# Sums of squares at the ends of five sub-layers: two ones-matmuls per token half in place of three

## The chip, the cores and the metric

The kernel runs on one core of one Trainium2 chip. The metric is the device time of one execution in microseconds (us), lower is better. TensorE (PE) does matmuls, VectorE (DVE) elementwise arithmetic, ScalarE (ACT) activations and copies with scaling; GpSimd (POOL) does little here, and SyncE (SP) issues the weight transfers.

## The reference

A trunk of two macaron layers over 272 tokens (16 meta tokens and 256 of input) with 1024 features. Each layer is three sub-layers, and every sub-layer is wrapped in an RMS norm before and one after:

```python
f = swiglu(rms_norm(h, g[0]), ...);  h = h + 0.5 * rms_norm(f, g[1])
m = mixer(rms_norm(h, g[2]));        h = h + rms_norm(m, g[3])
f = swiglu(rms_norm(h, g[4]), ...);  h = h + 0.5 * rms_norm(f, g[5])
```

`rms_norm(x, g) = x * rsqrt(mean(x*x) + 1e-6) * g`, the mean being over the 1024 features. The mixer of layer 0 is stick-breaking attention, that of layer 1 sliding-window attention. SwiGLU has 2816 hidden features. All is float32.

## The kernel before

The activations lie transposed: features on the 128 partitions, eight feature tiles (`KT` = 8) of 272 tokens. A weight is streamed in 1 MB panels by SP; ScalarE rounds each to `w_hi`, VectorE forms the rest `w_lo = raw - w_hi`, and every product is made of three matmuls (`w_lo*y_hi`, `w_hi*y_hi`, `w_hi*y_lo`, function `three`, lines 1222 to 1224). The six sub-layers u = 0 to 5 are ffn, sb, ffn, ffn, swa, ffn. The last one ends in code of its own; the five others end in the stretch that matters here, and there the engines run programs written out by hand, joined by semaphores.

At such an end TensorE finishes the eight output tiles f[0] to f[7] one after the other. ScalarE squares them from PSUM into `sq` as they come: tiles 0 and 1 together and 2 and 3 together (line 784), 4, 5 and 6 singly (line 792), and tile 7 in two token halves (line 797), each counted by semaphore `f_sq`. The halves (`token_halves`) are 136 tokens each in u = 0 to 3 and 128 in u = 4. VectorE adds part of the squares: it folds 2:4 onto 0:2 (L1148), adds the epsilon term to tile 0 (L1153 in an ffn, L1156 otherwise), folds 4:6 onto 0:2 (L1161), then tile 1 onto tile 0 (L1164). Each of these waits for the one before it through `f_acc`. Then it copies f[6] and f[7] out of PSUM (L1168).

TensorE sums over the partitions and over what is left of the tiles with matmuls whose weights are all ones (`post_sums`). For each token half it takes `sq[6]` (L1659), `sq[0]` (L1663) and `sq[7]` (L1665) into one accumulator. These are float32 matmuls, and each shows as two passes in the trace. The first matmul of the first half also counts `panel_done`, which frees the slot of the last weight panel. After the two halves two matmuls with no use for their result (`IDLE`, L1669) follow.

From a half's sum, ScalarE makes the norm factor by Ln (L804) and Exp (L807), half after half. VectorE then makes the new y_hi[0] for each half with L1176 and L1180, and with the second half's L1180 TensorE may begin the next sub-layer (L1287). VectorE goes on with L1184 and L1186 for y_lo[0] and with the update of x tile by tile (L1197, L1204), from which ScalarE makes y_hi[1] and the others (L567). Every engine takes its instructions in program order.

Of the kernel before, what the change touches and what calls it, by code (L numbers as in the profile page):

```python
# [30 lines left out]
L = META + SEQ  # L31
# [88 lines left out]
ALU = mybir.AluOpType  # L120
# [39 lines left out]
def out_tile(ps, t, d):  # L160

    if t.kind == "swa":
        bank, half = SW_OUT[d]
        return ps[:, bank, 256 * half:256 * half + 256]
    return ps[:, bank_out(t)[d], t.t_out:L]
# [12 lines left out]
def stays(t, d):  # L178

    return t.kind == "swa" and d < 4  # L180


def token_halves(t):

    mid = (t.t_out + L) // 2
    return (t.t_out, mid), (mid, L)
# [5 lines left out]
def bank_half(t):  # L192

    return (2, 3) if t.kind == "swa" else (bank_out(t)[2], bank_out(t)[1])


def bank_idle(t):

    return 4 if t.kind == "swa" else bank_out(t)[3]


def first_col(t, i):

    return META if t.kind == "swa" and i >= 2 else t.t_in
# [2 lines left out]
HEAD = 3  # L207

IDLE = 2

TOK_BANK, X_BANK = 4, 0

# [6 lines left out]
def build(nc, first_in, x_in, gains_in, sinks_in, row_in, panels_in, const_in, out):  # L219
    ctx = ExitStack()  # L220
    with ctx:
        def sb(name, shape, dt=F32):
            return ctx.enter_context(nc.sbuf_tensor(name, shape, dt))

        def sem(name):
            return ctx.enter_context(nc.semaphore(name))

        ps = ctx.enter_context(nc.psum_tensor("ps", [P, 8, 512], F32))
# [10 lines left out]
        sq = sb("sq", [P, KT, L])  # L239
# [97 lines left out]
        def cst(name, rows=P, a=0, b=None):  # L337
            lo, hi = CONST[name]
            return const[0:rows, lo + a:(hi if b is None else lo + b)]
# [23 lines left out]
        f_sq = sem("f_sq")  # L363
        f_saved = sem("f_saved")
        f_saved2 = sem("f_saved2")
        f_acc = sem("f_acc")
# [448 lines left out]
        def _(v):  # L815
# [68 lines left out]
            for t in SUBS:  # L884
                if t.kind == "ffn":
                    base = pairs_before[t.u]
                    t0 = t.t_in
# [218 lines left out]
                if t.u == 5:  # L1106
# [12 lines left out]
                    def result(n):  # L1119
# [25 lines left out]
                k, t0 = t.u, t.t_out  # L1145
# [1 line left out]
                v.wait_ge(f_sq, 7 * k + 2)  # L1147
                nc.vector.tensor_tensor(sq[:, 0:2, t0:L], sq[:, 0:2, t0:L], sq[:, 2:4, t0:L],  # L1148
                                        ALU.add).then_inc(f_acc, 1)
                v.wait_ge(f_acc, 4 * k + 1)  # L1150

                if t.kind == "ffn":
                    nc.vector.scalar_tensor_tensor(out=sq[:, 0, t0:L], in0=eps_ms[:, t0:L], scalar=float(KT),  # L1153
# [1 line left out]
                else:  # L1155
                    nc.vector.tensor_scalar(sq[:, 0, t0:L], sq[:, 0, t0:L], KT * EPS, None,  # L1156
                                            ALU.add).then_inc(f_acc, 1)
                v.wait_ge(f_acc, 4 * k + 2)

                v.wait_ge(f_sq, 7 * k + 4)  # L1160
                nc.vector.tensor_tensor(sq[:, 0:2, t0:L], sq[:, 0:2, t0:L], sq[:, 4:6, t0:L],  # L1161
                                        ALU.add).then_inc(f_acc, 1)
                v.wait_ge(f_acc, 4 * k + 3)
                nc.vector.tensor_tensor(sq[:, 0, t0:L], sq[:, 0, t0:L], sq[:, 1, t0:L], ALU.add).then_inc(f_acc, 1)  # L1164
                for d in range(6, 8):

                    v.wait_ge(f_sq, 7 * k + (5 if d == 6 else 7))
                    nc.vector.tensor_copy(fT[:, d, t0:L], out_tile(ps, t, d)).then_inc(f_saved2, 1)  # L1168
# [4 lines left out]
                for i, (c0, c1) in enumerate(token_halves(t)):  # L1173
# [5 lines left out]
                    c0 = max(c0, tn)  # L1179
# [38 lines left out]
        def _(pe):  # L1218
            def three(dst, slot, col, yh, yl, first, last, shared=False):

                pc = slice(col, col + P)
                nc.tensor.matmul(dst, w_lo[:, slot, pc], yh, start=first, stop=False, skip_group_check=shared)  # L1222
                nc.tensor.matmul(dst, w_hi[:, slot, pc], yh, start=False, stop=False, skip_group_check=shared)  # L1223
                return nc.tensor.matmul(dst, w_hi[:, slot, pc], yl, start=False, stop=last, skip_group_check=shared)  # L1224


            for t in SUBS:
                t0 = t.t_in
# [42 lines left out]
                for k in range(KT if t.u else 0):  # L1271
                    if k == KT - 1:
# [3 lines left out]
                                         start=True, stop=True).then_inc(pre_sum, 1)  # L1276
                    pe.wait_ge(yh_ready, KT * t.u + k + 1)
                    if k < KT - 1:
                        for i in range(head):
# [3 lines left out]
                            c0 = first_col(t, i)  # L1283
                            for c in range(2):
# [3 lines left out]
                                                 start=(k == 0), stop=False)  # L1288
                                nc.tensor.matmul(dst, w_hi[:, g % SLOTS, pc], y_hi[:, k, c0:L],  # L1289
                                                 start=False, stop=False)  # L1290
                        pe.wait_ge(yl_ready, KT * t.u + k + 1)
                        for i in range(head):
                            g, c0 = t.g0 + i, first_col(t, i)
# [4 lines left out]
                    else:  # L1298
                        pe.wait_ge(yl_ready, KT * t.u + k + 1)
                        for i in range(head):  # L1300
                            g, c0 = t.g0 + i, first_col(t, i)
                            for c in range(2):
                                mm = three(ps[:, BANK_IN[i][c], c0:L], g % SLOTS, 256 * k + P * c,
                                           y_hi[:, k, c0:L], y_lo[:, k, c0:L], False, True)
# [19 lines left out]
                if t.u == 0:  # L1324
# [3 lines left out]
                                     start=True, stop=True).then_inc(pre_sum, 1)  # L1328
# [4 lines left out]
                if t.kind == "sb":  # L1333
# [81 lines left out]
                    def out_column(d, js, first, last):  # L1415

                        for j in js:
                            g = t.g_out + j
                            for c in range(2):
                                mm = three(ps[:, bank_out(t)[d], 0:L], g % SLOTS, D * c + P * d, o_hi[:, 2 * j + c, :],  # L1420
                                           o_lo[:, 2 * j + c, :], first and j == 0 and c == 0, last and c == 1)
                        return mm
# [3 lines left out]
                    for st in range(SB_TILES + SB_FILL):  # L1426
                        if st < SB_TILES:
                            in_tile(st)
                        else:
                            d = st - SB_TILES  # L1430
# [6 lines left out]
                        for g in range(GROUPS):  # L1437
                            k = st - SB_AT[g]
# [149 lines left out]
                if t.u == 5:  # L1588
                    def token_three(n, slot, c, hh, hl, first, last):

                        at = D * c + 512 * (n % 2)
                        dst, cols = ps[:, TOK_BANK + n, :], slice(META + P * (n // 2), META + P * (n // 2) + P)
                        nc.tensor.matmul(dst, hh[:, cols], w_lo[:, slot, at:at + 512], start=first, stop=False)  # L1593
                        nc.tensor.matmul(dst, hh[:, cols], w_hi[:, slot, at:at + 512], start=False, stop=False)  # L1594
                        return nc.tensor.matmul(dst, hl[:, cols], w_hi[:, slot, at:at + 512], start=False, stop=last)  # L1595
# [16 lines left out]
                    for n in range(4):  # L1612
                        for j in range(4):
                            mm = nc.tensor.transpose(ps[:, X_BANK + n, P * j:P * j + P],
                                                     xT[:, 4 * (n % 2) + j, META + P * (n // 2):META + P * (n // 2) + P],
                                                     cst("ident"))
# [3 lines left out]
                    i = t.n_out - 1  # L1620
# [3 lines left out]
                    for n in range(4):  # L1624
                        for c in range(2):
                            mm = token_three(n, g % SLOTS, c, h_hi[:, 2 * i + c, :], h_lo[:, 2 * i + c, :], False, c == 1)
                        mm.then_inc(tok_done, 1)
                    break
                t0 = t.t_out

                def out_panel(i, it, first=False, last=False):
                    g = t.g_out + i
                    pe.wait_ge(lo_ready, 2 * g + 2 + 8 * it)

                    pe.wait_ge(hl_ready, pairs_before[t.u] + i + 1 + 4 * it)
                    for d in range(KT):
                        if first and d % 2 == 0:

                            pe.wait_ge((gate_ready, h_ready)[d // 2 % 2], pairs_before[t.u] + 10 + d // 4)
                        for c in range(2):  # L1640
                            mm = three(ps[:, bank_out(t)[d], t0:L], g % SLOTS, D * c + P * d,
                                       h_hi[:, 2 * i + c + 8 * it, t0:L], h_lo[:, 2 * i + c + 8 * it, t0:L],
                                       first and c == 0, last and c == 1)
                        if last:
                            mm.then_inc(f_done, 1)
                    if last:
                        post_sums()
                    else:
                        mm.then_inc(panel_done, 1)

                def post_sums():


                    if not stays(t, 0):
                        pe.wait_ge(f_saved, 3 * t.u + 2)
                    for i, (c0, c1) in enumerate(token_halves(t)):
                        bank = bank_half(t)[i]
                        pe.wait_ge(f_sq, 7 * t.u + 5)
                        mm = nc.tensor.matmul(ps[:, bank, c0:c1], cst("ones"), sq[:, 6, c0:c1], start=True, stop=False)  # L1659
                        if i == 0:  # L1660
                            mm.then_inc(panel_done, 1)
                        pe.wait_ge(f_acc, 4 * t.u + 4)
                        nc.tensor.matmul(ps[:, bank, c0:c1], cst("ones"), sq[:, 0, c0:c1], start=False, stop=False)  # L1663
                        pe.wait_ge(f_sq, 7 * t.u + 6 + i)
                        nc.tensor.matmul(ps[:, bank, c0:c1], cst("ones"), sq[:, 7, c0:c1],  # L1665
                                         start=False, stop=True).then_inc(post_sum, 1)
                    if t.u < 5:
                        for _ in range(IDLE):
                            nc.tensor.matmul(ps[:, bank_idle(t), t0:L], cst("ones"), sq[:, 0, t0:L], start=True, stop=True)  # L1669

                if t.kind == "sb":
                    pe.wait_ge(d_ready, PAIRS)
                    for j in range(t.n_out - 1):
                        for d in range(SB_FILL, KT):
                            if j == 0 and d >= KT - 2:
                                pe.wait_ge(ol_ready, d + 1)
                            mm = out_column(d, [j], True, False)
# [109 lines left out]
```

## Time and profile before

| what | value |
|---|---|
| three runs | 1038.04, 1038.10, 1039.09 us; median 1038.1 |
| profiled execution: span from first to last instruction | 1036.6 us; no other time is given for it |
| median of the runs less that span | 1.5 us |
| PE, PEld, DVE, ACT busy | 99%, 96%, 62%, 50% |
| mean granted TensorE clock | 0.999 |

A row of the timeline gives the start in us from the beginning of the span, then the duration in us, engine, line, operation, tiles and shapes, and in brackets the idle time before it with what ended it. PEld is the load of a matmul's stationary operand, which runs ahead of the matmul. The ends of matmuls are modelled, so starts are the safer numbers. Neighbouring instructions of one line are merged, with their number behind an x.

### The profile page before, as it was taken

Reading aid. Unit: us, or ns where it says so; the run is one execution under the profiler, and the core shown is the slowest. Engines: PE = TensorE matmul, PEld = TensorE weight load, DVE = VectorE, ACT = ScalarE, POOL = GpSimd, SP = SyncE. Lnnn points to the kernel's source line nnn. Section 1 sums busy time; section 2 is a strip of 40 time slices with the busy share of each in tenths; the row PEclk is TensorE's granted clock in tenths of the full one; section 3 lists DMA queues with packets and bytes.
Section 4 is the critical chain, followed back from the end, with each engine's and each line's share of the span. In section 5 each row is a group of like instructions: output and inputs, shape, how many; then the busy total and the mean of one; then the engine's idle time right before and its main releaser. Section 6 shows DMA issues by size and latency. Waiting matters only on the chain.

```text
span 1036.6 us, 19946 instructions
## 1 busy us (share of the span) xinstructions
PE 1024.9 (99%) x8028; PEld 994.0 (96%) x8028; DVE 641.2 (62%) x893; ACT 517.6 (50%) x740; POOL 16.7 (2%) x28
## 2 busy tenths in 40 slices
PE   9999999999999999999999999999999999999997
PEld 8999999999999999999999999999998899999886
DVE  6765553478775876554447755543589777765533
ACT  5643443446675564434345544443447755544433
POOL 0000000000000000000000000000023000000000
PEclk9999999999999999999999999999999999999999
DMA  8665555514333266445542755445513335655451
GB/s 328 218 228 167 187 174 166 183 58 148 138 127 118 82 208 236 164 164 186 178 163 82 239 174 191 166 167 183 179 41 123 121 125 194 233 181 198 168 183 41
DMA packets 24533, 171.26 MB, mean 165 GB/s; under 512 B 2976, under 2 KB 2976, under 8 KB 4384
## 3 DMA queue, kind: packets, MB, share of 16 engines
q1 hardware_dynamic: 24048, 169.49, 47.4%
q8 instruction: 41, 0.67, 0.3%
q10 hardware_dynamic: 432, 1.00, 0.2%
q14 instruction: 12, 0.10, 0.0%
HBM read 169.43 MB, written 1.05 MB: 164 GB/s over the span
## 4 chain that ended last, share of the span: by engine, by line
PE 95%; DVE 2%; ACT 2%; DMA 0%; issue 0%; DVEq 0%; POOL 0%; SPq 0%; ACTq 0%; POOLq 0%
PE ps L1222 25%; PE ps L1224 25%; PE ps L1223 25%; PE ps L1287 2%; PE ps L1296 2%; PE ps L1289 2%; PE ps L1594 2%; PE ps L1595 2%; PE ps L1593 2%; PE ps L1353 1%; PE ps L1408 1%; PE ps L1527 1%; PE ps L1499 1%; PE ps L1235 1%; DMA raw<-in_panels_dram 0%; PE ps L1515 0%
## 5 line engine op out<-in xcount | busy, mean ns | idle before, releaser
L553 ACT CAST w_hi<-raw 128x1024 fp32r<-128x1024 f32 x312 | 312.7, 1047 | 393.7 <-PE ps L1224 299.4
L821 DVE TENSOR_TENSOR w_lo<-raw,w_hi 128x1024 fp32r<-128x1024 f32 x312 | 370.2, 1225 | 191.0 <-ACT w_hi L553 190.5
L1222 PE MATMUL ps<-y_hi,w_lo 128*128 128x272 f32 (+1 forms) x1454 | 420.8, 289 | 0.1
L1224 PE MATMUL ps<-y_lo,w_hi 128*128 128x272 f32 (+1 forms) x1454 | 417.8, 287 | 0.0
L1223 PE MATMUL ps<-y_hi,w_hi 128*128 128x272 f32 (+1 forms) x1454 | 416.2, 286 | 0.0
L1222 PEld LDWEIGHTS ps<-y_hi,w_lo 128*128 128x128 f32 x1454 | 273.9, 188 | 1.9 <-issue 1.1
L1223 PEld LDWEIGHTS ps<-y_hi,w_hi 128*128 128x128 f32 x1454 | 273.9, 188 | 0.3
L1224 PEld LDWEIGHTS ps<-y_lo,w_hi 128*128 128x128 f32 x1454 | 274.0, 188 | 0.0
L1222 PE MATMUL ps<-h_hi,w_lo 128*128 (+1 forms) x528 | 152.1, 288 | 0.0
L1223 PE MATMUL ps<-h_hi,w_hi 128*128 (+1 forms) x528 | 152.0, 288 | 0.0
L1224 PE MATMUL ps<-h_lo,w_hi 128*128 (+1 forms) x528 | 151.3, 286 | 0.0
L1223 PEld LDWEIGHTS ps<-h_hi,w_hi 128*128 128x128 f32 x528 | 99.4, 188 | 0.0
L1222 PEld LDWEIGHTS ps<-h_hi,w_lo 128*128 128x128 f32 x528 | 99.4, 188 | 0.0
L1224 PEld LDWEIGHTS ps<-h_lo,w_hi 128*128 128x128 f32 x528 | 99.4, 188 | 0.0
L899 DVE TENSOR_TENSOR hid<-act,ps 128x544 f32<-128x544 f32 (+1 forms) x44 | 31.2, 710 | 70.3 <-PE ps L1224 70.3
L894 DVE TENSOR_TENSOR act<-ps,rms_inv 128x544 f32<-128x544 f32 (+1 forms) x44 | 31.5, 716 | 55.7 <-PE ps L1224 50.3
L1287 PE MATMUL ps<-y_hi,w_lo 128*128 128x272 f32 (+1 forms) x210 | 54.3, 291 | 3.4 <-DVE y_hi L1180 2.8
L1289 PE MATMUL ps<-y_hi,w_hi 128*128 128x272 f32 (+1 forms) x210 | 53.2, 286 | 0.0
L1287 PEld LDWEIGHTS ps<-y_hi,w_lo 128*128 128x128 f32 x210 | 39.5, 188 | 6.5 <-DVE y_hi L1180 4.9
L1289 PEld LDWEIGHTS ps<-y_hi,w_hi 128*128 128x128 f32 x210 | 39.5, 188 | 0.0
L567 ACT ACTIVATE y_hi<-xT,gains 128x272 fp32r<-128x272 f32 (+1 forms) x35 | 18.2, 521 | 35.1 <-DVE xT L1204 35.1
L1594 PE MATMUL ps<-w_hi,h_hi 128*128 128x512 f32 x88 | 34.7, 395 | 0.0
(192 smaller groups left out, 1051.4 us busy)
## 6 DMA issues: line engine op xcount, KB each, us to landing
raw<-in_panels_dram SPq DMA_DIRECT2D x156, 1024.0 KB, 4.9
first<-in_first_dram SPq DMA_DIRECT2D x3, 784.0 KB, 6.8
xT<-in_x_dram SPq DMA_DIRECT2D x1, 1088.0 KB, 13.4
out_dram<-fT SPq DMA_DIRECT2D x4, 256.0 KB, 2.0
const<-in_const_dram ACTq DMA_DIRECT2D x1, 920.0 KB, 10.2
first<-in_first_dram SPq DMA_DIRECT2D x2, 392.0 KB, 3.6
gain_row<-in_row_dram SPq DMA_DIRECT2D x1, 512.0 KB, 5.5
gains<-in_gains_dram ACTq DMA_DIRECT2D x1, 48.0 KB, 3.6
```

Of the source, the lines that this page charges most:

```text
L553: nc.scalar.copy(w_hi[:, g % SLOTS, part], raw_part(g, part)).then_inc(hi_ready, 1)
L821: nc.vector.tensor_tensor(w_lo[:, g % SLOTS, part], raw_part(g, part), w_hi[:, g % SLOTS, part].bitcast(F32), ALU.subtract).then_inc(lo_re ...
L894: nc.vector.tensor_tensor(act[:, j % 2, :, t0:L], ps[:, b0:b0 + 2, t0:L], spread(rms_inv, 2, t0), ALU.mult).then_inc(gate_ready, 1)
L899: nc.vector.tensor_tensor(hid[:, j % 2, :, t0:L], act[:, j % 2, :, t0:L], ps[:, b0:b0 + 2, t0:L], ALU.mult).then_inc(h_ready, 1)
L1222: nc.tensor.matmul(dst, w_lo[:, slot, pc], yh, start=first, stop=False, skip_group_check=shared)
L1223: nc.tensor.matmul(dst, w_hi[:, slot, pc], yh, start=False, stop=False, skip_group_check=shared)
L1224: return nc.tensor.matmul(dst, w_hi[:, slot, pc], yl, start=False, stop=last, skip_group_check=shared)
L1287: nc.tensor.matmul(dst, w_lo[:, g % SLOTS, pc], y_hi[:, k, c0:L], start=(k == 0), stop=False)
L1289: nc.tensor.matmul(dst, w_hi[:, g % SLOTS, pc], y_hi[:, k, c0:L], start=False, stop=False)
L1296: nc.tensor.matmul(ps[:, BANK_IN[i][c], c0:L], w_hi[:, g % SLOTS, pc], y_lo[:, k, c0:L], start=False, stop=False)
L1593: nc.tensor.matmul(dst, hh[:, cols], w_lo[:, slot, at:at + 512], start=first, stop=False)
L1594: nc.tensor.matmul(dst, hh[:, cols], w_hi[:, slot, at:at + 512], start=False, stop=False)
```

## The change

VectorE now does all the adding but that of tile 7. After the epsilon term it adds `sq[1]`, `sq[4]` and `sq[5]` onto `sq[0]` one tile at a time, then `sq[6]` in the two token halves. TensorE starts a half's sum only when the half of `sq[0]` is finished (`f_acc` at 6 for the first and 7 for the second half), and takes two matmuls per half, `sq[0]` and `sq[7]`. `f_acc` counts seven a sub-layer in place of four. `panel_done` is counted by the matmul of `sq[0]`, since that is the first one now. The copies of f[6] and f[7] stand behind the adds, as they did.

```diff
+F_ACC = 7
...
-                v.wait_ge(f_acc, 4 * k + 1)
+                v.wait_ge(f_acc, F_ACC * k + 1)
...
-                v.wait_ge(f_acc, 4 * k + 2)
-
-                v.wait_ge(f_sq, 7 * k + 4)
-                nc.vector.tensor_tensor(sq[:, 0:2, t0:L], sq[:, 0:2, t0:L], sq[:, 4:6, t0:L],
-                                        ALU.add).then_inc(f_acc, 1)
-                v.wait_ge(f_acc, 4 * k + 3)
+                v.wait_ge(f_acc, F_ACC * k + 2)
                 nc.vector.tensor_tensor(sq[:, 0, t0:L], sq[:, 0, t0:L], sq[:, 1, t0:L], ALU.add).then_inc(f_acc, 1)
+                for d in (4, 5):
+                    v.wait_ge(f_acc, F_ACC * k + d - 1)
+                    v.wait_ge(f_sq, 7 * k + d - 1)
+                    nc.vector.tensor_tensor(sq[:, 0, t0:L], sq[:, 0, t0:L], sq[:, d, t0:L], ALU.add).then_inc(f_acc, 1)
+                v.wait_ge(f_acc, F_ACC * k + 5)
+                v.wait_ge(f_sq, 7 * k + 5)
+                for c0, c1 in token_halves(t):
+                    nc.vector.tensor_tensor(sq[:, 0, c0:c1], sq[:, 0, c0:c1], sq[:, 6, c0:c1], ALU.add).then_inc(f_acc, 1)
...
                     for i, (c0, c1) in enumerate(token_halves(t)):
                         bank = bank_half(t)[i]
-                        pe.wait_ge(f_sq, 7 * t.u + 5)
-                        mm = nc.tensor.matmul(ps[:, bank, c0:c1], cst("ones"), sq[:, 6, c0:c1], start=True, stop=False)
+                        pe.wait_ge(f_acc, F_ACC * t.u + 6 + i)
+                        mm = nc.tensor.matmul(ps[:, bank, c0:c1], cst("ones"), sq[:, 0, c0:c1], start=True, stop=False)
                         if i == 0:
                             mm.then_inc(panel_done, 1)
-                        pe.wait_ge(f_acc, 4 * t.u + 4)
-                        nc.tensor.matmul(ps[:, bank, c0:c1], cst("ones"), sq[:, 0, c0:c1], start=False, stop=False)
                         pe.wait_ge(f_sq, 7 * t.u + 6 + i)
                         nc.tensor.matmul(ps[:, bank, c0:c1], cst("ones"), sq[:, 7, c0:c1],
                                          start=False, stop=True).then_inc(post_sum, 1)
```

## Rows read from the trace of the kernel before

**Rows 1.** The page: granted clock in 40 slices, and the chain by engine.
```profile
PEclk9999999999999999999999999999999999999999
...
PE 95%; DVE 2%; ACT 2%; DMA 0%; issue 0%; DVEq 0%; POOL 0%; SPq 0%; ACTq 0%; POOLq 0%
```

**Rows 2.** Windows between ends: stretch, its length, busy us by engine, clock, DMA.
```profile
549.00:748.00 199.00, 198.90 (x1582) 198.60 (x1581) 114.85 (x132) 90.53 (x109) 0.00 (x0) 1.00 0.50 170
752.30:838.00 85.70, 84.97 (x753) 78.44 (x752) 69.74 (x187) 55.58 (x143) 15.70 (x21) 1.00 0.32 106
```

**Rows 3.** Waits, whole span: who waited for whom, total us, times, longest.
```profile
PEld ps L1287 <- DVE y_hi L1180: 4.9, 5, 1.0
DVE sq L1176 <- ACT post_f L807: 4.4, 5, 0.9
```

**Rows 4.** Timeline of the end of sub-layer 0 (ffn), 204.5 to 209.9.
```profile
204.53 0.88 ACT L792 ACTIVATE sq<-ps 128x272 f32<-128x272 f32 x2
...
204.93 0.44 DVE L1153 SCALAR_TENSOR_TENSOR sq<-eps_ms,sq 128x272 f32<-128x272 f32 x1
...
205.51 0.73 DVE L1161 TENSOR_TENSOR sq<-sq 128x544 f32<-128x544 f32 x1
...
205.79 0.42 ACT L792 ACTIVATE sq<-ps 128x272 f32<-128x272 f32 x1
...
206.27 0.44 DVE L1164 TENSOR_TENSOR sq<-sq 128x272 f32<-128x272 f32 x1
...
206.63 0.80 DVE L1168 COPY fT<-ps 128x272 f32<-128x272 f32 x2
206.76 0.30 PEld L1663 LDWEIGHTS ps<-sq,const 128*128 128x128 f32 x2
...
206.99 0.31 PEld L1665 LDWEIGHTS ps<-sq,const 128*128 128x128 f32 x2
...
207.53 0.28 ACT L804 ACTIVATE post_ln<-ps 128x136 f32<-128x136 f32 x1 [0.57 <-PE ps L1665]
...
207.68 0.31 PEld L1665 LDWEIGHTS ps<-sq,const 128*128 128x128 f32 x2
...
207.85 0.32 ACT L807 ACTIVATE post_f<-post_ln 128x136 f32<-128x136 f32 x1
...
208.23 0.28 ACT L804 ACTIVATE post_ln<-ps 128x136 f32<-128x136 f32 x1
208.30 0.36 DVE L1176 SCALAR_TENSOR_TENSOR sq<-fT,gg,post_f 128x136 f32<-128x136 f32 x1 [0.87 <-ACT post_f L807]
...
208.92 0.35 DVE L1176 SCALAR_TENSOR_TENSOR sq<-fT,gg,post_f 128x136 f32<-128x136 f32 x1
...
209.66 0.19 PEld L1287 LDWEIGHTS ps<-y_hi,w_lo 128*128 128x128 f32 x1 [0.98 <-DVE y_hi L1180]
```

**Rows 5.** Lines by form, VectorE, 204 to 842: busy us, mean ns.
```profile
L1164 DVE TENSOR_TENSOR sq<-sq 128x272 f32<-128x272 f32 x4 | 1.8, 442 | 0.1
...
L1180 DVE TENSOR_TENSOR y_hi<-sq,pre_ms 128x136 fp32r<-128x136 f32 x8 | 2.4, 300 | 0.3
```

**Rows 6.** Timeline of VectorE at the end of sub-layer 1 (sb).
```profile
340.87 0.30 DVE L1156 TENSOR_SCALAR sq<-sq 128x272 f32<-128x272 f32 x1
...
342.10 0.44 DVE L1164 TENSOR_TENSOR sq<-sq 128x272 f32<-128x272 f32 x1
```

**Rows 7.** Timelines of VectorE and TensorE, end of sub-layer 4 (swa).
```profile
838.10 0.29 DVE L1156 TENSOR_SCALAR sq<-sq 128x256 f32<-128x256 f32 x1
...
839.16 0.42 DVE L1164 TENSOR_TENSOR sq<-sq 128x256 f32<-128x256 f32 x1
...
839.64 0.49 PE L1663 MATMUL ps<-sq,const 128*128 128x128 f32 x2 [0.56 <-DVE sq L1164]
```

**Rows 8.** Timeline of ScalarE in the head of sub-layer 1.
```profile
221.44 1.98 ACT L553 CAST w_hi<-raw 128x1024 fp32r<-128x1024 f32 x2
```

**Rows 9.** Timeline of TensorE at the start of the kernel.
```profile
1.12 5.81 PE L1235 MATMUL ps<-post_ln 128*128 128x272 f32 x12 [1.12 <-POOL post_ln L501]
```

## The prediction, made before the changed kernel was run

> **What bounds the kernel now.** I read the page first. The chain that ended last is 95% TensorE, and the granted clock is full in every slice [rows 1]. Then the windows: inside an ffn TensorE is busy 198.90 of 199.00 us, before and in swa 84.97 of 85.70 [rows 2]. So there is hardly any slack between the ends that could swallow a late start, and a TensorE that starts a sub-layer later ends it later by as much. Then the waits: TensorE loses 4.9 us in five waits for L1180, one at each end, and VectorE waits 4.4 us in five for L807 just ahead of it [rows 3]. The five ends are where time can be won or lost. Last, the timelines of the ends [rows 4, 6, 7], which give the order of the last releases.
>
> The reader is to see this chain in the first end [rows 4]: L1164 ends at 206.27 + 0.44 = 206.71, and the load for L1663 starts at 206.76, 0.05 later. L1665 of the first half follows at 206.99, Ln of the first half at 207.53, Exp at 207.85, L1176 at 208.30. The second half's L1176 stands at 208.92, and L1287 at 209.66. L1659 had run while TensorE waited, so of the first half's three matmuls only two stand behind VectorE's last add. The same at swa, more clearly: L1663 starts at 839.64 after 0.56 us idle, 0.06 after L1164's end at 839.58 [rows 7]. All five ends show this; the ends at 545 and 748 repeat the first with 1.34 us from L1153's start to L1164's, as there.
>
> **The change part by part.**
>
> *TensorE, taken out.* One matmul per half, 0.23 us of pitch each (206.76 to 206.99 [rows 4]). The first half's lay in the wait, so taking it out gives nothing. Behind VectorE's last add stand two matmuls, `sq[0]` and `sq[7]`, before and after. The second half's does lie on the second half's path: its L1665 stands (207.68 - 206.99) = 0.69, three pitches, behind the first's, and will stand two, 0.46, behind it. That is 0.23 us won on the second half alone.
>
> *VectorE, put in.* Before, two instructions follow the epsilon term: a fold of 544 elements (0.73) and one of 272. After, up to the first half's release, there are four: three of 272 at 0.442 and one of 136, taken at the 0.300 of L1180, the same operation and shape [rows 5]. Each needs the result of the one before. L1161 ends at 206.24 and L1164 starts at 206.27 [rows 4], so I take a gap of 0.035 in front of each. The sum is 3 x 0.442 + 0.300 + 4 x 0.035 = 1.766 us from the end of the epsilon term.
>
> In the first end this begins at 204.93 + 0.44 = 205.37. Before, VectorE had waited there for the square of tile 5 (ScalarE's pair ends at 204.53 + 0.88 = 205.41, L1161 at 205.51), some 0.1 us; now the fold of tile 1 fills that. Tile 5 is then wanted only at 206.33, tile 6 (ready at 205.79 + 0.42 = 206.21) at 206.80. No add waits for a square. The first half of `sq[0]` is ready at 205.37 + 1.77 = 207.14 in place of 206.71: 0.42 us later unrounded. Three ffn ends: 1.26 us.
>
> In sb the epsilon term is shorter and ends at 340.87 + 0.30 = 341.17, so 342.94 against 342.54: 0.40 us [rows 6]. In swa nothing waited before; tiles have 256 columns, so 3 x 0.42 + 0.29 + 0.14 = 1.69 from 838.39, 840.08 against 839.58: 0.50 us [rows 7].
>
> *The second half and the order behind it.* Its add has no wait on the first's, and an independent instruction starts before its forerunner's end (L1168 at 206.63, L1164's end 206.71 [rows 4]). So it starts some 0.22 behind the first, well within TensorE's 0.46. In the first end the second half's L1665 then goes to 207.68 + 0.42 - 0.23 = 207.87, 0.19 later. But ScalarE takes Ln and Exp of the first half first: Exp at 208.27, Ln of the second at 208.5 to 208.6 for 208.23 before. On VectorE the first half's L1176 and L1180, 0.42 later too, stand in front of the second half's L1176, which before started 0.62 behind the first (208.30 to 208.92). Whatever the second half wins, its L1176 comes at 209.34. The first half sets the end, and L1287 moves by the whole 0.42.
>
> *Moved.* The two copies of f[6] and f[7], 0.80 us together, start at about 207.35 and end at 208.15; L1176 comes at 208.72, so they stay hidden. If L1176 came before 208.15 they would show. `panel_done` is counted some 0.8 us later in an ffn. Who waits for it is ScalarE's L553, in the next head at 221.44 [rows 8], 14 us on; it would cost something only if that cast followed within a microsecond. The weight transfers wait for `lo_ready` alone and are issued by nothing that moves here. L1184, L1186, the updates of x and the L567 behind them are all behind VectorE's L1180 and move with it, so L1287 of k = 1 does too.
>
> *Sum.* 1.26 + 0.40 + 0.50 = 2.16 us. Against its own time the profiled execution goes from a span of 1036.6 to 1038.8; with the 1.5 us by which the median of the runs stands above that span, 1038.1 becomes **1040.3 us**.
>
> *Bounds.* Nothing shows a 136-element add on these tiles, or five dependent adds in a row. From below, if each added step started as the independent copy does, 0.36 behind the last, four gaps of 0.115 fall away: 0.0 to 0.1 us an end for the first half, and some 0.4 us in all. From above, a half-size add could cost no less than a 272 one: 0.14 more an end, 2.9 us in all. I take the dependent gap, since all of these adds wait through `f_acc` as L1161 and L1164 do.
>
> The Trainium skill, "VectorE: DVE Perf Modes", in its section on the TRN2 errata, says that an operation on SBUF pays a fixed cost per instruction, so many small tiles pay it many times; it speaks against this change, and the trace agrees: 2 x 0.442 - 0.73 = 0.16 us is what splitting a fold in two costs. The same section's table has 58 cycles and one per element at 0.96 GHz, which is 344 ns for 272 elements; the trace has 442, so the measurement decides. By the table's figure the first half would come hardly later in an ffn (3 x 0.344 + 0.202 + 0.14 = 1.37 from the epsilon term's end, against 1.34 now), and the sum would be near 0.2 us.
>
> **The rivals.**
>
> *The second half sets the end.* Then each end pays 0.23 less: 2.16 - 1.15 = 1.0, **1039.1 us**. For it: the first half's Ln and Exp take 0.64 (207.53 to 207.85 + 0.32), so the second's end at about 208.87, and its L1176 starts at 208.92 [rows 4], hardly later. Against it: both engines serve the first half first, and it is 0.42 late there.
>
> *A late start is swallowed.* Heads or mixers could be waiting for weights. For it: sb and swa have some idle, 0.73 us in swa [rows 2]. Against it: most of that is issue time, and ffn has 0.10. At the most the three sub-layers that are mixers or follow them swallow theirs, about half of the sum: **1039.2 us**.
>
> *Faster.* VectorE's chain is no later than before (each dependent step at 0.34 or under, not 0.477), and the second half sets the end. This wins 0.23 us an end, **1036.9 us**. It decides from a step of 0.34; the rows have 0.442 for the instruction alone, so it would take adds that overlap though they wait. Even so it stays within what can be told from no change.
>
> *ScalarE's second half gets late as well.* If Ln waits out Exp and L1176 starts 0.14 rather than 0.06 after Exp, it is at 209.41 for 209.34: 0.07 to 0.15 an end, **1040.8 us**.
>
> *The clock falls.* TensorE would stand still some 0.7 us ahead of the sums, where L1659 had filled most of the wait, and about 1.3 in swa; behind the sums it would stand a little longer than now. At swa it already stood 0.56 us before L1663, at full clock [rows 1, 7]. The twelve passes at the kernel's start, after 1.12 us idle, took 5.81 us [rows 9]; if those ran at half, one fall costs half of that, 2.9 us: **1043.2 us**. The Trainium skill, "TensorE: Matmul & The Clock Gate", section on the HAM clock gate, says that an idle array drops to 1.2 GHz; no end of before shows it.
>
> **How the numbers follow.** The forecast holds at 0.73, the second half 0.08, swallowed 0.06, faster 0.03, ScalarE 0.06, clock 0.04. About what can be told from no change here is 0.2%, 2.1 us, since three runs of one kernel span 1.05 us; the line is at 1040.2, and my forecast lies all but on it. With a run-to-run scatter of 0.3 to 0.4 us I give 0.41 of the forecast's 0.73 to slower and 0.32 to no difference. Slower is then 0.41 + 0.06 + 0.04 = 0.51, the same 0.32 + 0.08 + 0.06 + 0.01 = 0.47, faster 0.02. The range runs from the two rivals near 1039.1, less scatter, to ScalarE's with scatter: 1038.9 to 1041.2. The likeliest alone has 1039.8 to 1040.8.
>
> **What would show it.** In the trace after, from the epsilon term's end: three VectorE adds at a pitch of 0.48 and a first half add of 0.30, and the first ones-matmul's load 0.05 behind that, 1.8 us from the epsilon term's end. TensorE idle some 0.7 us ahead of the sums in ffn and sb and about 1.3 in swa. First-half Ln 0.42 us later relative to the last f matmul, second-half L1176 still 0.62 behind the first, and L1287 later by 0.4 to 0.5 us at each of the five ends; windows between the ends unchanged in length. The forecast is wrong if adds of `sq[0]` overlap, if the second half's L1176 comes closer behind the first than now, or if the window after a late start is shorter.

## The result, and the profile after

Over 13 runs of each on the same chips the changed kernel has a median of 1040.61 us and the kernel before 1038.58 us, 2.03 us apart. The ratio by these runs is 1.0018, with a 95% interval of 1.0011 to 1.0025, so 1.1 to 2.6 us slower. The forecast was 2.16 us (1040.3 us). The loss is clear of zero and lies just under the 0.2% that the prediction took as its line.

The span of the profiled execution is 1039.1 us for 1036.6. The page after, which answers to [rows 1]:

```profile
PE 1022.3 (98%) x8008; PEld 991.5 (95%) x8008; DVE 644.5 (62%) x908; ACT 517.1 (50%) x740; POOL 16.8 (2%) x28
...
PEclk9999999999999999999999999999999999999999
...
PE 91%; DVE 4%; ACT 3%; DMA 1%; issue 1%; DVEq 0%; POOL 0%; SPq 0%; ACTq 0%; POOLq 0%
```

TensorE has 20 passes fewer and 2.6 us less busy time than the 1024.9 us of before, and the span is 2.5 us longer: what was taken off this engine was not what it was waiting for. The clock stayed full. TensorE's share of the chain fell from 95% to 91%, but this is no measure of the change: 4% of the span is some 40 us. The chain as it is followed back after goes through VectorE, ScalarE and a weight transfer at places where before it stayed on TensorE, such as 329 to 338, and the windows between the ends did not get longer by more than 0.1 us (below).

The waits of the whole span, after (who waited for whom, total us, times, longest), which answer to [rows 3]:

```profile
PEld ps L1292 <- DVE y_hi L1185: 6.0, 5, 1.2
...
PEld ps L1664 <- issue: 3.9, 4, 1.0
...
DVE sq L1181 <- ACT post_f L809: 3.7, 5, 0.8
...
PEld ps L1664 <- DVE sq L1169: 1.6, 1, 1.6
```

L1664 and L1668 are now the matmuls of `sq[0]` and `sq[7]`, L1292 is the next sub-layer's first. The wait at L1292 grew from 4.9 to 6.0 us, by 0.23 us an end: TensorE has one matmul less to do ahead of it. A new wait stands ahead of the sums, up to 1.0 us each at four ends and 1.6 in swa. At the four it is put down to issue and in swa to VectorE's half add, and this difference in the name is a hint, as experiment 5 shows.

The timeline of the first end after, VectorE and ScalarE and then TensorE's loads, to be laid beside [rows 4]:

```profile
204.99 0.44 DVE L1155 SCALAR_TENSOR_TENSOR sq<-eps_ms,sq 128x272 f32<-128x272 f32 x1
...
205.46 0.44 DVE L1161 TENSOR_TENSOR sq<-sq 128x272 f32<-128x272 f32 x1
...
205.94 0.92 DVE L1165 TENSOR_TENSOR sq<-sq 128x272 f32<-128x272 f32 x2
...
206.89 0.51 DVE L1169 TENSOR_TENSOR sq<-sq 128x136 f32<-128x136 f32 x2
...
207.32 0.78 DVE L1173 COPY fT<-ps 128x272 f32<-128x272 f32 x2
...
208.07 0.28 ACT L806 ACTIVATE post_ln<-ps 128x136 f32<-128x136 f32 x1 [1.06 <-PE ps L1668]
...
208.61 0.27 ACT L806 ACTIVATE post_ln<-ps 128x136 f32<-128x136 f32 x1
...
208.85 0.36 DVE L1181 SCALAR_TENSOR_TENSOR sq<-fT,gg,post_f 128x136 f32<-128x136 f32 x1 [0.75 <-ACT post_f L809]
...
209.46 0.35 DVE L1181 SCALAR_TENSOR_TENSOR sq<-fT,gg,post_f 128x136 f32<-128x136 f32 x1
```

```profile
207.31 0.30 PEld L1664 LDWEIGHTS ps<-sq,const 128*128 128x128 f32 x2 [1.00 <-issue]
207.53 0.31 PEld L1668 LDWEIGHTS ps<-sq,const 128*128 128x128 f32 x2
...
210.20 0.19 PEld L1292 LDWEIGHTS ps<-y_hi,w_lo 128*128 128x128 f32 x1 [1.21 <-DVE y_hi L1185]
```

From 205.46 to 206.89 VectorE makes three adds at a pitch of 0.48 us, and none of them waits for a square. A half add takes 0.30 us (296 ns in the mean of eight; the row of 0.51 holds both halves, which overlap), so the first half of `sq[0]` is ready at 206.89 + 0.30 = 207.19. This is 1.76 us behind the end of the epsilon term (205.43), where 1.77 had been worked out. TensorE's load follows 0.12 us behind it, at 207.31. In swa it is another figure:

```profile
841.77 0.49 DVE L1169 TENSOR_TENSOR sq<-sq 128x128 f32<-128x128 f32 x2
842.11 0.30 PEld L1664 LDWEIGHTS ps<-sq,const 128*128 128x128 f32 x2 [1.60 <-DVE sq L1169]
```

There a half add takes 0.29 us, and the load at 842.11 is 0.05 us behind 842.06.

The best ruler for the whole is the stretch from the end of the epsilon term to the load for the next sub-layer's first matmul. It needs no common zero of two traces. Read at all five ends of each kernel:

| us | ffn 0 | sb 1 | ffn 2 | ffn 3 | swa 4 | sum |
|---|---|---|---|---|---|---|
| before | 4.29 | 4.32 | 4.28 | 4.29 | 4.06 | 21.24 |
| after | 4.77 | 4.77 | 4.76 | 4.78 | 4.57 | 23.65 |
| longer | 0.48 | 0.45 | 0.48 | 0.49 | 0.51 | 2.41 |
| forecast | 0.42 | 0.40 | 0.42 | 0.42 | 0.50 | 2.16 |

Windows of after from the load at L1292 to the end of the next epsilon term, answering to [rows 2]:

```profile
550.09:749.07 198.98, 198.89 (x1579) 198.58 (x1580) 114.86 (x131) 90.19 (x109) 0.00 (x0) 1.00 0.49 170
753.85:840.35 86.50, 85.76 (x757) 79.23 (x758) 70.44 (x188) 55.91 (x144) 15.74 (x21) 1.00 0.32 107
```

The same stretches of before:

```profile
548.73:747.69 198.96, 198.86 (x1579) 198.56 (x1580) 114.94 (x131) 90.22 (x109) 0.00 (x0) 1.00 0.50 170
751.98:838.39 86.41, 85.68 (x756) 79.15 (x757) 70.42 (x188) 55.92 (x144) 15.70 (x21) 1.00 0.32 107
```

They are as long as they were to within 0.1 us. Of the other windows, the one up to sb's end went from 131.51 to 131.39 us, and the first, the third and the last changed by 0.06 us at most. So hardly anything between the ends gives a late start back or adds to it: together they are 0.07 us longer, and 2.41 of the 2.5 us are in the ends.

### The profile page after: what moved, and what is told of

It reads as the page before. It is cut to its first block, busy times and chain, and to the rows that moved or that the text cites. A ratio compares the mean times of both kernels' runs of the same rounds, so it can differ in the third digit from the quotient of the medians.

```text
span 1039.1 us, 19931 instructions
## 1 busy us (share of the span) xinstructions
PE 1022.3 (98%) x8008; PEld 991.5 (95%) x8008; DVE 644.5 (62%) x908; ACT 517.1 (50%) x740; POOL 16.8 (2%) x28
## 4 chain that ended last, share of the span: by engine, by line
PE 91%; DVE 4%; ACT 3%; DMA 1%; issue 1%; DVEq 0%; POOL 0%; SPq 0%; ACTq 0%; POOLq 0%
PE ps L1227 24%; PE ps L1229 24%; PE ps L1228 24%; PE ps L1292 2%; PE ps L1301 2%; PE ps L1294 2%; PE ps L1599 2%; PE ps L1600 2%; PE ps L1598 2%; ACT w_hi L555 1%; DMA raw<-in_panels_dram 1%; PE ps L1358 1%; PE ps L1413 1%; PE ps L1532 1%; PE ps L1504 1%; DVE w_lo L823 1%
## 5 line engine op out<-in xcount | busy, mean ns | idle before, releaser
L555 ACT CAST w_hi<-raw 128x1024 fp32r<-128x1024 f32 x312 | 312.6, 1047 | 393.4 <-PE ps L1229 300.5
L1292 PE MATMUL ps<-y_hi,w_lo 128*128 128x272 f32 (+1 forms) x210 | 54.3, 291 | 4.5 <-DVE y_hi L1185 3.9
L1292 PEld LDWEIGHTS ps<-y_hi,w_lo 128*128 128x128 f32 x210 | 39.5, 188 | 7.7 <-DVE y_hi L1185 6.0
```

The lines of the kernel that those rows point to most:

```text
L555: nc.scalar.copy(w_hi[:, g % SLOTS, part], raw_part(g, part)).then_inc(hi_ready, 1)
L1292: nc.tensor.matmul(dst, w_lo[:, g % SLOTS, pc], y_hi[:, k, c0:L], start=(k == 0), stop=False)
```

## The experiments

Each ran beside the kernel before on the same chip. Times are medians of 11 runs (5 in experiment 3), ratios are to the kernel before with their 95% interval; the kernel before had 1038.22 us (27 runs) beside experiments 1 to 4 and 1038.34 (33 runs) beside 5 to 8. Single runs of one kernel lie up to 1.5 us apart even in the 13 runs above (1037.85 to 1039.35), so the times say which way and the stretches say how much. A stretch is the ruler of the table above, given in its order; each is read from one profiled execution.

**1. The matmuls alone.** VectorE as before, two matmuls a half; tile 6 is left out of the sum.

```diff
-                        pe.wait_ge(f_sq, 7 * t.u + 5)
-                        mm = nc.tensor.matmul(ps[:, bank, c0:c1], cst("ones"), sq[:, 6, c0:c1], start=True, stop=False)
+                        pe.wait_ge(f_acc, 4 * t.u + 4)
+                        mm = nc.tensor.matmul(ps[:, bank, c0:c1], cst("ones"), sq[:, 0, c0:c1], start=True, stop=False)
                         if i == 0:
                             mm.then_inc(panel_done, 1)
-                        pe.wait_ge(f_acc, 4 * t.u + 4)
-                        nc.tensor.matmul(ps[:, bank, c0:c1], cst("ones"), sq[:, 0, c0:c1], start=False, stop=False)
```

> One part alone: VectorE's adds as before, TensorE takes two ones-matmuls per half (sq[0], sq[7]); tile 6's square is left out of the sum. The measure at each end is the stretch from the end of the epsilon term to the load for the first matmul of the next sub-layer (L1287): before 4.29, 4.32, 4.28, 4.29, 4.06 us, after 4.77, 4.77, 4.76, 4.78, 4.57. First-half theory: the matmul that goes lay in a wait, so the stretch stays; it grows by the 0.07 us that after shows between VectorE's add and TensorE's first load if this comes from having no matmul ahead of the wait, 4.36 at the first four ends: 1038.6 to 1038.9 us. Rival, the second half or the number of matmuls sets: 0.23 us less an end, 4.06, 1037.4 us.

1038.73 us, ratio 1.0002 (0.9993 to 1.0011). Stretches 4.35, 4.37, 4.34, 4.36 and 4.06. Taking a matmul out of each half won nothing; the 0.23 us that it frees in the second half never reaches L1287. Four ends are 0.05 to 0.07 us longer than before and swa is not. At the first end:

```profile
206.47 0.44 DVE L1164 TENSOR_TENSOR sq<-sq 128x272 f32<-128x272 f32 x1
```

```profile
207.03 0.30 PEld L1659 LDWEIGHTS ps<-sq,const 128*128 128x128 f32 x2 [0.58 <-issue]
```

The load, now that of `sq[0]`, is 0.12 us behind the add's end at 206.91, where before it was 0.05.

**2. The adds alone.** VectorE as after, three matmuls a half; tile 6 is counted twice.

```diff
-                        pe.wait_ge(f_acc, F_ACC * t.u + 6 + i)
-                        mm = nc.tensor.matmul(ps[:, bank, c0:c1], cst("ones"), sq[:, 0, c0:c1], start=True, stop=False)
+                        pe.wait_ge(f_sq, 7 * t.u + 5)
+                        mm = nc.tensor.matmul(ps[:, bank, c0:c1], cst("ones"), sq[:, 6, c0:c1], start=True, stop=False)
                         if i == 0:
                             mm.then_inc(panel_done, 1)
+                        pe.wait_ge(f_acc, F_ACC * t.u + 6 + i)
+                        nc.tensor.matmul(ps[:, bank, c0:c1], cst("ones"), sq[:, 0, c0:c1], start=False, stop=False)
```

> The other part alone: VectorE's adds as in the changed kernel, TensorE takes three matmuls per half as before (sq[6] ahead of the wait, so tile 6 is counted twice). First-half theory: the extra matmul lies in the wait again and the time stays that of the changed kernel, 4.70 to 4.77 us an end, 1040.3 to 1040.6 us; at 4.70 if the late first load comes from having no matmul ahead of the wait. Rival, matmuls of the second half set: 0.23 us more an end, 5.00, 1041.8 us.

1040.73 us, ratio 1.0023 (1.0014 to 1.0032). Stretches 4.71, 4.70, 4.70, 4.72, 4.57: the loss is here with no matmul saved, but for 0.06 us at each of the first four ends, and a matmul more per half costs nothing. The time is 0.1 us above what was expected. Its first end, VectorE's half adds, ScalarE and then TensorE's loads:

```profile
206.82 0.51 DVE L1169 TENSOR_TENSOR sq<-sq 128x136 f32<-128x136 f32 x2
```

```profile
207.94 0.28 ACT L806 ACTIVATE post_ln<-ps 128x136 f32<-128x136 f32 x1 [1.00 <-PE ps L1670]
208.25 0.32 ACT L809 ACTIVATE post_f<-post_ln 128x136 f32<-128x136 f32 x1
208.63 0.28 ACT L806 ACTIVATE post_ln<-ps 128x136 f32<-128x136 f32 x1
```

```profile
206.30 0.30 PEld L1664 LDWEIGHTS ps<-sq,const 128*128 128x128 f32 x2
207.17 0.30 PEld L1668 LDWEIGHTS ps<-sq,const 128*128 128x128 f32 x2 [0.57 <-DVE sq L1169]
...
208.09 0.31 PEld L1670 LDWEIGHTS ps<-sq,const 128*128 128x128 f32 x2
```

The second half's Ln comes 0.69 us behind the first's here and 0.54 behind it in after (208.07 to 208.61); the next sub-layer's first load does not follow it. The add of the first half ended at 206.82 + 0.30 = 207.12, and the load is at 207.17, 0.05 behind. In after it is 0.12 behind.

**3. One dependent add more.** The changed kernel with tile 5 added a second time ahead of the halves.

```diff
-F_ACC = 7
+F_ACC = 8
...
+                nc.vector.tensor_tensor(sq[:, 0, t0:L], sq[:, 0, t0:L], sq[:, 5, t0:L], ALU.add).then_inc(f_acc, 1)
+                v.wait_ge(f_acc, F_ACC * k + 6)
...
-                        pe.wait_ge(f_acc, F_ACC * t.u + 6 + i)
+                        pe.wait_ge(f_acc, F_ACC * t.u + 7 + i)
```

> The changed kernel with one more dependent add of 272 elements in VectorE's chain (tile 5's square is counted twice). First-half theory: each end grows by 0.477 us (0.46 in swa), to 5.25, 2.37 us in all, 1043.0 us. Rival, the adds are partly covered by TensorE or ScalarE, or a late start is swallowed by the next sub-layer: under 1.2 us in all, under 1041.8 us.

1043.11 us, ratio 1.0047 (1.0033 to 1.0061). Stretches 5.25, 5.25, 5.24, 5.25, 5.04: each end grew by the whole pitch of an add, 0.47 to 0.48 us, and the time by 2.5 us over the changed kernel's. What is added on this chain is paid in full, to within 0.01 us.

**4. Tile 6's half adds left out.**

```diff
-F_ACC = 7
+F_ACC = 5
...
-                v.wait_ge(f_acc, F_ACC * k + 5)
-                v.wait_ge(f_sq, 7 * k + 5)
-                for c0, c1 in token_halves(t):
-                    nc.vector.tensor_tensor(sq[:, 0, c0:c1], sq[:, 0, c0:c1], sq[:, 6, c0:c1], ALU.add).then_inc(f_acc, 1)
...
-                        pe.wait_ge(f_acc, F_ACC * t.u + 6 + i)
+                        pe.wait_ge(f_acc, F_ACC * t.u + 5)
```

> The changed kernel without the two half adds of tile 6 (its square is left out of the sum). First-half theory: the release comes 0.335 us earlier, 4.43 us an end, 1.67 us less in all, 1038.9 us. Rival, ScalarE's or TensorE's second half holds the end at after's place: 4.77 us and 1040.6 us.

1039.32 us, ratio 1.0010 (1.0001 to 1.0019). Stretches 4.44, 4.45, 4.43, 4.45, 4.26, each 0.31 to 0.33 us shorter than after; 4.43 was expected. The slope is one in this direction too. The time is 0.4 us above the expectation, inside its interval.

**5. Without the wait on f_saved.**

```diff
-                    if not stays(t, 0):
-                        pe.wait_ge(f_saved, 3 * t.u + 2)
```

> The changed kernel without TensorE's wait on f_saved ahead of the sums (the order of ScalarE's squares behind its copies already covers it). In after, TensorE's first load came 0.12 us behind VectorE's half add at four ends and 0.05 behind it in swa, the one end without this wait. Theory: a second wait ahead of the one that comes last costs this 0.07 us; then the stretch from the epsilon term to L1287 is 4.70 at the first four ends, 0.28 us less in all, 1040.3 us. Rival: it comes from TensorE standing still, or from the half add; then 4.77 stays and 1040.6 us.

1040.35 us, ratio 1.0024 (1.0015 to 1.0033). Stretches 4.70, 4.70, 4.70, 4.71, 4.58. The first four lose 0.06 to 0.07 us and swa, which has no such wait, stays. The times, 1040.35 for 1040.61, are too close together to show this by themselves. At the first end:

```profile
206.28 0.51 DVE L1169 TENSOR_TENSOR sq<-sq 128x136 f32<-128x136 f32 x2
```

```profile
206.63 0.30 PEld L1662 LDWEIGHTS ps<-sq,const 128*128 128x128 f32 x2 [0.94 <-DVE sq L1169]
```

The load is 0.05 behind the add's end at 206.58, with TensorE's loads idle for 0.94 us, nearly as long as in after. So it is not idleness that made the load late but the second wait ahead of it, and with that wait gone the trace names VectorE's add as the releaser, where after had "issue". In before, L1659 carried that wait while there was time.

**6. The pair fold kept.** Tiles 4 and 5 in one fold, then tile 1, then tile 6 in halves.

```diff
-F_ACC = 7
+F_ACC = 6
...
+                v.wait_ge(f_sq, 7 * k + 4)
+                nc.vector.tensor_tensor(sq[:, 0:2, t0:L], sq[:, 0:2, t0:L], sq[:, 4:6, t0:L],
+                                        ALU.add).then_inc(f_acc, 1)
+                v.wait_ge(f_acc, F_ACC * k + 3)
                 nc.vector.tensor_tensor(sq[:, 0, t0:L], sq[:, 0, t0:L], sq[:, 1, t0:L], ALU.add).then_inc(f_acc, 1)
-                for d in (4, 5):
-                    v.wait_ge(f_acc, F_ACC * k + d - 1)
-                    v.wait_ge(f_sq, 7 * k + d - 1)
-                    nc.vector.tensor_tensor(sq[:, 0, t0:L], sq[:, 0, t0:L], sq[:, d, t0:L], ALU.add).then_inc(f_acc, 1)
-                v.wait_ge(f_acc, F_ACC * k + 5)
+                v.wait_ge(f_acc, F_ACC * k + 4)
...
-                        pe.wait_ge(f_acc, F_ACC * t.u + 6 + i)
+                        pe.wait_ge(f_acc, F_ACC * t.u + 5 + i)
```

> The changed kernel, but with the fold of tiles 4 and 5 as one instruction of 544 elements and then tile 1 onto tile 0, as before; tile 6 in halves as in the change, two matmuls per half. This leaves of the change the half adds and the matmuls. First-half theory: release 1.68 us behind the epsilon term in an ffn, stretch 4.69 there, 4.72 in sb, 4.37 in swa (after 4.77, 4.77, 4.57); 0.5 us less in all than after, 1040.1 us. Rival, all of the loss is in the tile-by-tile adds: the stretches go back to 4.29, 4.32 and 4.06, 1038.2 to 1038.6 us.

1040.58 us, ratio 1.0023 (1.0014 to 1.0032): by the time no different from after, half a microsecond above what was expected, so the time does not confirm the smaller loss and the stretches alone show it. They are 4.69, 4.79, 4.67, 4.69 and 4.39, 23.23 us in sum, 0.42 less than after and 1.99 more than before. So the larger part of the loss, about 2.0 of 2.4 us, is tile 6's place in the chain, with the late load in it. Adding tile by tile costs the rest, about 0.1 us in an ffn and 0.18 in swa, the one end where the fold had not waited for a square. In sb it costs nothing (4.77 against 4.79, 4.72 expected).

**7. Before, its last add in halves.** What the change teaches, put to the kernel before: the first half's release can come before the second's is made.

```diff
+F_ACC = 5
...
-                nc.vector.tensor_tensor(sq[:, 0, t0:L], sq[:, 0, t0:L], sq[:, 1, t0:L], ALU.add).then_inc(f_acc, 1)
+                for c0, c1 in token_halves(t):
+                    nc.vector.tensor_tensor(sq[:, 0, c0:c1], sq[:, 0, c0:c1], sq[:, 1, c0:c1], ALU.add).then_inc(f_acc, 1)
...
-                        pe.wait_ge(f_acc, 4 * t.u + 4)
+                        pe.wait_ge(f_acc, F_ACC * t.u + 4 + i)
```

> The kernel before with only its last add (tile 1 onto tile 0) in two token halves, three matmuls as before. First-half theory: the first half is released 0.14 us earlier, and the half square of tile 7 is there just in time; stretch 4.15 to 4.17 at the ffn ends, 4.18 in sb, 3.93 in swa; 0.6 to 0.7 us less than before in all, 1037.6 to 1038.0 us. Rival, the second half holds the end: no change.

1037.57 us, ratio 0.9992 (0.9983 to 1.0001). The ffn and swa stretches are 4.14, 4.13, 4.15 and 3.92, each 0.14 to 0.15 us shorter than before. The interval of the ratio just takes in no change, so by the times this gain is not shown. The end of sb in this one profiled execution was disturbed and is left out (below).

**8. The same, with epsilon put into the last add in sb and swa.** L1156, which added it there, is gone.

```diff
-                else:
-                    nc.vector.tensor_scalar(sq[:, 0, t0:L], sq[:, 0, t0:L], KT * EPS, None,
-                                            ALU.add).then_inc(f_acc, 1)
...
+                        add = nc.vector.scalar_tensor_tensor(out=sq[:, 0, c0:c1], in0=sq[:, 0, c0:c1], scalar=KT * EPS,
+                                                             in1=sq[:, 1, c0:c1], op0=ALU.add, op1=ALU.add)
```

> As the kernel before with its last add in halves, and in sb and swa the constant epsilon goes into that add as its second operation, so L1156 is gone. First-half theory: in swa VectorE's chain has no waiting in it and the release comes a further 0.33 us earlier, from L1148's start to L1287 4.61 us where before has 5.07; in sb nothing more, since the fold waits for tile 5's square. 1.0 us less than before in all, 1037.3 to 1037.6 us. Rival, the second half holds the end or another wait takes over in swa: as with the halves alone or no change.

1037.52 us, ratio 0.9991 (0.9982 to 1.0001), span 1035.8 us. The ffn stretches are 4.15, 4.14 and 4.15. From the start of the first fold to the next sub-layer sb takes 5.20 us for 5.38 before, and swa 4.78 for 5.07, not the 4.61 expected: the second fold now waits 0.19 us for ScalarE's square of tile 5, which it had not waited for before. VectorE of this kernel in swa:

```profile
836.80 0.69 DVE L1150 TENSOR_TENSOR sq<-sq 128x512 f32<-128x512 f32 x1
837.68 0.69 DVE L1160 TENSOR_TENSOR sq<-sq 128x512 f32<-128x512 f32 x1 [0.19 <-ACT sq L794]
838.40 0.49 DVE L1167 SCALAR_TENSOR_TENSOR sq<-sq 128x128 f32<-128x128 f32 x2
```

By the two ratios it is 2.8 us under the changed kernel (1.0018 and 0.9991 of 1038), and their intervals do not meet. Its median is 0.8 us under that of the kernel before, and the interval of this just takes in no change; the stretches, shorter by 0.9 us together, point the same way.

## Why the prediction was right

*What bounds.* Right: the windows between the ends kept their length to within 0.12 us, so all of a late start is paid (experiment 3: 0.48 us put in, 0.47 to 0.48 out, five times).

*TensorE, taken out.* Right: worth nothing (experiment 1), and putting the matmul back costs nothing (experiment 2). The first half's lay in the wait. Taking out the second half's does win time for its own Ln, and this is lost to the order of ScalarE and VectorE: the second half's L1181 came 0.61 us behind the first's in after, as it had 0.62 in before.

*VectorE, put in.* Right to a hundredth: 1.76 us from the epsilon term to the release for 1.77. The pitch of a dependent add was 0.48, and none waited for a square. The lower bound, adds that overlap though they wait, is ruled out. The half add took 0.30, so the upper bound is too. TensorE's matmuls stood still for 0.82 us ahead of the sums at the first end, 0.68 in sb and 1.40 in swa, where 0.7 and 1.3 had been named.

*The step that was short* is TensorE's first load, which the prediction took at 0.05 us behind VectorE's last add. It was 0.12 at four ends: L1659 had been what took the wait on `f_saved`, and with it gone that wait stands ahead of the one that comes last. This is 4 x 0.07 = 0.28 us, and 2.16 + 0.28 = 2.44 against the 2.41 read from the stretches. Experiments 1, 2 and 5 show it by having it, not having it, and taking it away. The trace of before had a sign of it, at L1659 itself:

```profile
206.32 0.30 PEld L1659 LDWEIGHTS ps<-sq,const 128*128 128x128 f32 x2
342.10 0.30 PEld L1659 LDWEIGHTS ps<-sq,const 128*128 128x128 f32 x2
838.58 0.30 PEld L1659 LDWEIGHTS ps<-sq,const 128*128 128x128 f32 x2
```

The squares of tile 6 that L1659 waits for ended at 206.21, 341.99 and 838.54. The load came 0.11 us behind at the four ends with a wait on `f_saved`, of which the first two are shown, and 0.04 behind in swa, which has none.

*The number.* That the forecast of 2.16 us lies so near the 2.03 of the medians is in part luck. The sum was 0.25 us short of what the stretches show, and the medians came out lower than the 2.5 us between the two spans. The runs' 1.1 to 2.6 us hold 2.16 and 2.41 alike, so the times cannot tell the two apart.

*Moved.* Right as far as the trace goes: the copies ended at 207.32 + 0.78 = 208.10, ahead of L1181 at 208.85, and the head behind was no longer for `panel_done`.

*The rivals.* The second half as the setter and TensorE's matmul count fell with experiments 1 and 2. The faster end fell with the pitch of 0.48, the swallowed start with experiment 3, and ScalarE's late second half with the 0.61 us. The clock stayed full at all five ends, the 1.4 us pause of TensorE's matmuls in swa included, so the clock rival did not come in. The chances had leaned to slower by over 0.2%, 0.51 to 0.47 for no difference; the ratio of the runs, 0.18%, fell just on the other side of that line, which the 2.16 us had lain all but on.

## What to carry to other kernels

Count only what stands behind the last release. A matmul that runs while its engine waits for another is free, so giving its work to the engine that is waited for lengthens the chain by all of it. Where a result is used in halves, make its last step in halves too, and leave the steps ahead of it whole. When an instruction is dropped, look at which waits it was taking early for those behind it.

## What the runs showed of the hardware that was not expected

A second wait ahead of the one that comes last, though its semaphore had been reached 2.6 us earlier at the first end (204.70, the end of ScalarE's second copy), made TensorE's next load 0.07 us later (0.11 to 0.12 for 0.05), at four ends and in the changed kernel and experiments 1, 3, 4 and 6 alike; without it (experiments 2 and 5, and swa everywhere) it was 0.05 to 0.06. It was tried with this one wait, on `f_saved`; whether any second wait costs the same is not shown.

The one profiled execution of experiment 7 shows what a late transfer can do at sb's end. In ScalarE's program a cast of a weight panel (L555) stands ahead of the squares, and it had to wait 2.64 us for a panel that landed late:

```profile
339.75 1.05 ACT L555 CAST w_hi<-raw 128x1024 fp32r<-128x1024 f32 x1 [2.64 <-DMA raw<-in_panels_dram]
```

Windows of the same end (from and to, length, busy us of PE, PEld, VectorE, ScalarE and GpSimd, granted clock, DMA):

```profile
342.10:343.80 1.70, 0.00 (x0) 0.00 (x0) 1.29 (x3) 1.70 (x7) 0.00 (x0) 1.00 0.47 198
343.80:344.60 0.80, 0.47 (x2) 0.30 (x2) 0.77 (x3) 0.79 (x3) 0.00 (x0) 0.94 0.00 0
344.60:348.70 4.10, 3.93 (x14) 3.30 (x14) 2.23 (x7) 1.95 (x5) 0.00 (x0) 0.60 0.00 0
348.70:352.00 3.30, 3.15 (x23) 2.93 (x24) 3.21 (x9) 0.72 (x2) 0.00 (x0) 1.00 0.02 5
```

TensorE had been busy until 342.06, stood still for 1.8 us and, after one ones-matmul, for 0.3 us more, and then ran at 1.2 GHz for most of 4.1 us (a mean of 0.60; from 344.6 to 347.6 the granted clock was 0.50); the end of sb took 5.30 us by the ruler above, where 4.18 had been expected. This is the clock rival's mechanism, seen once in ten profiles. Its price can be read here: from VectorE's first half add (end 344.60) to the next sub-layer's first load (348.74) it took 4.14 us, at this kernel's first end 2.95 (206.41 to 209.36), so 1.2 us, where the rival had 2.9. The stretch ahead of this end was 2.6 us longer than before (134.08 us for 131.51), and the two together are most of the 3.9 us by which this run, 1041.46 us, lies above its kernel's median. In the changed kernel TensorE's matmuls pause for up to 1.4 us ahead of the sums (swa) and in experiment 3 for 1.7, both at full clock; what a longer pause there would do no run shows. Why the panel was late in this execution stays open.
